# Value steps and gate chunks in a finer order, three chunks loaded in halves, and a conv bias as a 32nd tap

### Which function is being tuned?

```python
# layer 0
h = rms_norm(x, g); proj = h @ w_in
# mixer A: gelu, layer_norm of v, causal spatial gating; mixer B: three groups of dilated attention
out = einsum('brnhqk,brnkhd->brnqhd', probs, v)      # v = h @ w_v
x = x + concat([a_out, b_out]) @ w_out
x = x + (silu(rms_norm(x) @ w_gate) * (rms_norm(x) @ w_up)) @ w_down
# layer 1
c = proj[..., :512] * sigmoid(proj[..., 512:1024])
c = causal_depthwise_conv(c, conv_c_w) + conv_c_b    # 31 taps
c = silu(layer_norm(c, c_ln_g, c_ln_b))
d = gate_b * causal_depthwise_conv(gate_c * hv, conv_d_w)
x = x + concat([c, d]) @ w_out                       # and a second SwiGLU FFN
```

### What was edited?

The 16 value steps keep their first eight and then alternate between the batches so that `k` 4 and 5 end with step 12. Three chunks whose slots are freed by the value steps (the last gate chunk of the third FFN block and the two behind it) are loaded in two halves, the first halves after step 12. The gate of the first FFN block goes over four rows of group 1, four of group 2, and then in pairs of rows. Parts of the output projection's rows and the near products change places with transposes in attention; one transpose of x comes a row earlier; a `split_lo` on DVE comes ahead of a root. The conv bias is written as a 32nd column of the products, and the separate adds go.

```diff
@@ -34,7 +34,7 @@
 
-POOL_TAPS = [(2, 0), (2, 1), (3, 0), (3, 1)]
+POOL_TAPS = [(2, 0), (3, 0), (2, 1), (3, 1)]
 CHUNK = 2048
@@ -171,6 +171,7 @@
 
+IN_PARTS = range(C_F0_GATE[2][-1], C_F0_GATE[2][-1] + 3)
 FULL = {}
@@ -213,7 +214,9 @@
 BATCH = HEADS // 2
-STEPS = [(batch, k) for half in range(2) for batch in range(2) for k in range(4 * half, 4 * half + 4)]
+STEPS = [(0, 0), (0, 1), (0, 2), (0, 3), (1, 0), (1, 1), (1, 2), (1, 3), (0, 4), (1, 4), (0, 5), (1, 5), (0, 6), (0, 7), (1, 6), (1, 7)]
+HALF_FREE = STEPS.index((1, 5)) + 1
+BATCH_END = [STEPS.index((batch, KD - 1)) + 1 for batch in range(2)]
 FILLS = 2 * len(STEPS)
@@ -490,6 +493,10 @@
             return ap.rearrange("p m (i r) -> p m r i", r=CLASSES)
+
+        def bias_column(i, n):
+
+            return vecs[:, V_CB + i:V_CB + i + 1].to_broadcast([P, n])
 
@@ -558,11 +565,21 @@
                 src = w_all[CHUNK_AT[c]:CHUNK_AT[c + 1]].rearrange("(p n) -> p n", n=n)
+                if c in IN_PARTS:
+                    load(raw(c)[:, n // 2:n], src[:, n // 2:n], loaded[raw_slot(c)])
+                    return
                 if c == N_CHUNKS - 1:
...
                 load(raw(c), src, loaded[raw_slot(c)])
+
+            def first_parts():
+                sp.wait_ge(step_used, HALF_FREE)
+                for c in IN_PARTS:
+                    n = chunk_size(c)
+                    load(raw(c)[:, 0:n // 2], w_all[CHUNK_AT[c]:CHUNK_AT[c + 1]].rearrange("(p n) -> p n", n=n)[:, 0:n // 2],
+                         first_parts_loaded)
 
@@ -601,7 +618,10 @@
                 load(xres[j * G:(j + 1) * G], xres_d.rearrange("(r t) (j c) -> t j r c", r=GROUPS, j=COLS)[:, j], xres_loaded)
-            for c in range(C_OUT + RING + 1, N_CHUNKS):
+            for c in range(C_OUT + RING + 1, IN_PARTS[0]):
+                chunk(c)
+            first_parts()
+            for c in range(IN_PARTS[0], N_CHUNKS):
                 chunk(c)
@@ -676,11 +696,14 @@
                 rotate(i)
+            pool.wait_ge(norm_ready, 2)
+            for n in range(2):
+                pool.tensor_copy(taps_pool[:, n, :, C_TAPS], bias_column(2 + n, OWN // 2)).then_inc(bias_in, 1)
             pool.wait_ge(cT_ready, 1)
...
                     pool.wait_ge(taps_added, n - 1)
-                pool.tensor_tensor(taps_pool[:, n % 2], *tap_products(i, OWN // 2 * e, OWN // 2), ALU.mult)\
+                pool.tensor_tensor(taps_pool[:, n % 2, :, 0:C_TAPS], *tap_products(i, OWN // 2 * e, OWN // 2), ALU.mult)\
                     .then_inc(taps_ready, 1)
@@ -864,7 +887,7 @@
 
-                act.wait_ge(step_used, KD + 4 * (e + 1))
+                act.wait_ge(step_used, BATCH_END[e])
                 act.activation(as_slots(cat[:, 4 + 2 * e:6 + 2 * e, :]),
@@ -889,10 +912,10 @@
             prob_copy(7)
-            for s in range(4, KD + 5):
+            for s in range(4, BATCH_END[0] + 1):
                 even_fill(s)
             concat_b(0)
-            for s in range(KD + 5, len(STEPS)):
+            for s in range(BATCH_END[0] + 1, len(STEPS)):
                 even_fill(s)
@@ -959,6 +982,7 @@
             cd_scaled(sil[:, 0, :], LIN_GATE, 1, ACT.Sigmoid, (0, 1)).then_inc(cd_act, 1)
+            act.activation(taps_act[:, :, C_TAPS], bias_column(1, OWN), ACT.Copy).then_inc(bias_in, 1)
             act.wait_ge(cd_done, 1)
@@ -1304,8 +1328,8 @@
             grain(18)
+            grain(19)
             turn_kq(11)
-            grain(19)
             turn_kq(12)
@@ -1321,6 +1345,8 @@
                             pe.wait_ge(*ready)
+                        if len(banks) < GROUPS and (r, i) == (GROUPS - 1, 2):
+                            turn_x(tr, which, 0)
                         ins = wide_row(cc, ii, k + i, r, banks, x, False, i == 2)
@@ -1331,7 +1357,6 @@
                 if len(banks) < GROUPS:
-                    turn_x(tr, which, 0)
                     turn_x(tr, which, 1)
@@ -1350,13 +1375,13 @@
 
-            def gated_row(k):
+            def gated_row(k, groups=range(GROUPS)):
                 c = C_OUT + k // 2
...
                     pe.wait_ge(*raw_ready(c))
-                for r in range(GROUPS):
+                for r in groups:
                     ins = wide_row(c, k % 2, k, r, OUT, cat, k == 0, False)
-                if k % 2 == 1:
+                if k % 2 == 1 and r == GROUPS - 1:
                     ins.then_inc(chunk_done, 1)
@@ -1365,20 +1390,22 @@
             gated_row(1)
+            gated_row(2, (0,))
             score_pair(1)
-            gated_row(2)
+            gated_row(2, (1, 2))
             turn_probs(0)
             turn_probs(1)
-            gated_row(3)
+            gated_row(3, (0, 1))
             score_pair(2)
             pe.wait_ge(act_evac, len(ACT_TILES))
-            weigh_near(0)
             turn_probs(2)
             turn_probs(3)
-            weigh_near(1)
+            weigh_near(0)
             pe.wait_ge(xn_copied, 2 * CLASSES)
+            pe.wait_ge(pT_ready, BATCH)
             for s in range(len(STEPS)):
                 if s == 4:
+                    weigh_near(1)
                     pe.wait_ge(pT_ready, HEADS)
@@ -1387,6 +1414,8 @@
                     turn_probs(4 + s)
+                    if s == 0:
+                        gated_row(3, (2,))
                 elif s == 4:
@@ -1408,9 +1437,10 @@
 
-                for r in range(GROUPS):
-                    pe.wait_ge(xT_ready, r + 1)
-                    for k in range(KD):
+                for r, rows_in in ((0, range(KD)), (1, range(4)), (2, range(4)), (1, (4, 5)), (2, (4, 5)), (1, (6, 7)), (2, (6, 7))):
+                    if rows_in[0] == 0:
+                        pe.wait_ge(xT_ready, r + 1)
+                    for k in rows_in:
                         c = C_F0_GATE[0][k // 2]
@@ -1419,7 +1449,7 @@
                         turn_x(TR_X1, 0, GROUPS - 1)
-                    elif r == 1:
+                    elif r == 1 and rows_in[0] == 0:
                         mean_squares(0)
@@ -1453,6 +1483,8 @@
                 pe.wait_ge(*raw_ready(C_F0_UP[b][i]))
+                if i == 0:
+                    pe.wait_ge(first_parts_loaded, 16 * len(IN_PARTS))
                 n = F0_BLOCKS[b] // COLS
@@ -1558,7 +1590,7 @@
 
-            pe.wait_ge(conv_done, 1)
+            pe.wait_ge(taps_added, len(POOL_TAPS))
             average(c_acc, MEAN).then_inc(mean_done, 1)
@@ -1754,9 +1786,9 @@
                     link(v.bn_aggr(mv[0:Q, a, :], bn[0:Q, a, :]))
+                split_lo(9)
                 link(v.tensor_scalar(st_m[0:Q, 0:2], mv[0:Q, :, 1], EPS, None, ALU.add))
                 rsqrt(2, Q)
-                split_lo(9)
                 v.wait_ge(gmlp_loaded, 48)
@@ -1951,7 +1983,7 @@
 
-                v.tensor_tensor(taps_dve[:, 0:n], *tap_products(i, 0, n), ALU.mult).then_inc(taps_mine, 1)
+                v.tensor_tensor(taps_dve[:, 0:n, 0:C_TAPS], *tap_products(i, 0, n), ALU.mult).then_inc(taps_mine, 1)
 
@@ -1963,30 +1995,24 @@
 
-            def conv_bias(e):
-                i = slice(2 * e, 2 * e + 2)
-                b = vecs[:, V_CB + 2 * e:V_CB + 2 * e + 2].unsqueeze(2).to_broadcast([P, 2, OWN])
-                return v.tensor_tensor(c_acc[:, i, :], c_acc[:, i, :], b, ALU.add)
-
+            link(v.tensor_copy(taps_dve[:, :, C_TAPS], bias_column(0, OWN)), fence=False)
             v.wait_ge(cT_ready, 1)
...
             own_sums(0, OWN)
+            v.wait_ge(bias_in, 3)
             pool_sums(0)
...
             link(v.tensor_reduce(c_acc[:, 1, :], taps_act[:], AXX, ALU.add))
-            link(conv_bias(0))
+            pool_sums(2)
             v.wait_ge(cd_act, 3)
             scaled_product(h[:, 1, :], GC_HV, 1, sil[:, 1, :]).then_inc(y_ready, 1)
-            pool_sums(2)
             pool_sums(3)
-            v.wait_ge(taps_added, len(POOL_TAPS))
-            conv_bias(1).then_inc(conv_done, 1)
             v.wait_ge(yT_ready, 1)
...
             link(v.tensor_tensor(d_acc, d_acc, d_tap, ALU.add))
-            v.wait_ge(conv_done, 1)
+            v.wait_ge(taps_added, len(POOL_TAPS))
             v.wait_ge(mean_done, 1)
```

More of the change, by code:

```diff
@@ L310, in build @@
             with ExitStack() as conv:
-                taps_pool = alloc(conv, "taps_pool", [P, 2, OWN // 2, C_TAPS])
-                taps_act = alloc(conv, "taps_act", [P, OWN, C_TAPS])
+                taps_pool = alloc(conv, "taps_pool", [P, 2, OWN // 2, C_TAPS + 1])
+                taps_act = alloc(conv, "taps_act", [P, OWN, C_TAPS + 1])
                 cT = alloc(conv, "cT", [P, 4, Q])
@@ L323, in build @@
             with ExitStack() as conv_dve:
-                taps_dve = alloc(conv_dve, "taps_dve", [P, OWN, C_TAPS])
+                taps_dve = alloc(conv_dve, "taps_dve", [P, OWN, C_TAPS + 1])
             with ExitStack() as ffn1:
@@ L368, in build @@
             sem(n) for n in ("cd_done", "cd_act", "c_ready", "y_ready", "cT_ready", "yT_ready", "gb_ready"))
-        taps_scaled = sem("taps_scaled")
+        taps_scaled, bias_in = sem("taps_scaled"), sem("bias_in")
```

(6 more changed lines are left out.)

### What does the profiler show before the change?

One profiled execution on the slowest core, in us unless ns is written; L12 is line 12 of the kernel. 1 busy time (PEld: TensorE's weight loads), 2 busy tenths in 40 slices (PEclk: granted clock), 3 DMA queues, 4 the chain that ended last, 5 costly groups with the idle time before them and its releaser, 6 DMA issues.

```text
span 386.7 us, 9002 instructions; the slowest of 8 cores (380.7 to 386.7 us)
## 1 busy us (share of the span) xinstructions
PE 369.6 (96%) x3969; PEld 234.9 (61%) x3969; DVE 131.6 (34%) x313; ACT 108.6 (28%) x235; POOL 51.0 (13%) x81
## 2 busy tenths in 40 slices
PE   6999989999999999999999999999999899999965
PEld 6998789933687568887556654455555553334211
DVE  1886893280394454221211000100237942000000
ACT  2862832521453644222310200110308320011000
POOL 1020193035076000000000000000008300000000
PEclk9899999999999999999999999999999999999999
DMA  7999999805999999992979999999999999999994
GB/s 130 278 335 298 278 348 314 318 22 167 309 346 343 336 347 334 325 335 100 292 243 301 336 338 337 347 347 341 341 344 317 321 326 339 348 346 346 342 337 161
DMA packets 22054, 116.12 MB, mean 300 GB/s; under 512 B 3392, under 2 KB 4640, under 8 KB 11392
## 3 DMA queue, kind: packets, MB, share of 16 engines
q1 hardware_dynamic: 21728, 115.20, 90.3%
q10 hardware_dynamic: 288, 0.36, 0.3%
HBM read 115.29 MB, written 0.26 MB: 299 GB/s over the span
## 4 chain that ended last, share of the span: by engine, by line
PE 71%; DMA 11%; DVE 10%; ACT 2%; POOL 2%; issue 1%; SPq 0%; DVEq 0%; ACTq 0%; POOLq 0%
PE ps L1257 29%; DMA slots<-w_all 11%; PE ps L1502 9%; PE ps L1205 6%; PE ps L1464 4%; PE ps L1010 4%; PE ps L1021 4%; PE ps L1012 3%; PE ps L1011 3%; PE ps L1223 3%; DVE w_lo L1668 2%; POOL taps_pool L683 2%; DVE c_acc L1963 1%; DVE tiles L1704 1%; DVE st_m L1674 1%
## 5 line engine op out<-in xcount | busy, mean ns | idle before, releaser
L1257 PE MATMUL ps<-slots,xT_g 128*32 128x256 f32 x1152 | 64.2, 380 | 0.4 <-DVE xT_g L1890 0.3
L1257 PEld LDWEIGHTS ps<-slots,xT_g 128*32 128x32 f32 x1152 | 36.9, 110 | 24.9 <-issue 1.4
L1010 PE MATMUL ps<-w_hi,xg 128*128 128x512 f32 (+1 forms) x108 | 44.1, 408 | 1.2 <-DVE w_lo L1668 1.2
L1012 PE MATMUL ps<-w_lo,xg 128*128 128x512 f32 (+1 forms) x108 | 42.7, 395 | 0.0
L1011 PE MATMUL ps<-w_hi,xg 128*128 128x512 f32 (+1 forms) x108 | 42.6, 395 | 0.0
L1502 PE MATMUL ps<-slots,x3T 128*64 128x512 f32 (+1 forms) x192 | 38.8, 559 | 0.0
L683 POOL TENSOR_TENSOR taps_pool<-cT,vecs 128x992 f32<-128x992 f32 x4 | 10.6, 2672 | 167.6 <-ACT cT L965 167.6
L1257 PE MATMUL ps<-slots,cat 128*32 128x512 f32 (+1 forms) x384 | 32.4, 487 | 0.0
L1010 PEld LDWEIGHTS ps<-w_hi,xg 128*128 128x128 f32 (+1 forms) x108 | 27.2, 252 | 3.6 <-DVE w_lo L1668 1.5
L1257 PE MATMUL ps<-slots,hT 128*32 128x256 f32 x528 | 29.1, 379 | 0.0
L1012 PEld LDWEIGHTS ps<-w_lo,xg 128*128 128x128 f32 (+1 forms) x108 | 27.2, 252 | 2.4
(11 more groups left out here) (178 smaller groups left out, 399.2 us busy)
## 6 DMA issues: line engine op xcount, KB each, us to landing
slots<-w_all SPq DMA_DIRECT2D x83, 1024.0 KB, 18.7
slots<-w_all SPq DMA_DIRECT2D x16, 768.0 KB, 18.0
slots<-w_all SPq DMA_DIRECT2D x18, 512.0 KB, 19.5
xT<-xT_d SPq DMA_DIRECT2D x8, 256.0 KB, 9.1
slots<-w_all SPq DMA_DIRECT2D x8, 256.0 KB, 9.7
v<-rows_d SPq DMA_DIRECT2D x1, 512.0 KB, 11.6
xres<-xres_d SPq DMA_DIRECT2D x4, 96.0 KB, 19.1
xn<-sguw_d SPq DMA_DIRECT2D x1, 288.0 KB, 12.8
```

The lines of the kernel that those rows point to most:

```text
L1010: pe.matmul(o, x_hi, hi, start=first, stop=False)
L1012: return pe.matmul(o, x_hi, lo, start=False, stop=last)
L1257: ins = pe.matmul(o, x[:, k, G * r:G * (r + 1)], columns_of(j), start=first, stop=last, skip_group_check=True)
```

### How fast was the old version?

| | |
|---|---|
| time, median of 3 runs | 404.44 us (388.88 to 405.47) |
| the profiled execution's own time | 388.53 us |
| span of the profiled core (slowest of 8, 380.7 to 386.7 us) | 386.7 us |
| busy: PE, PEld, DVE, ACT, POOL | 369.6, 234.9, 131.6, 108.6, 51.0 us |
| weights and inputs read | 115.29 MB, 299 GB/s over the span |
| GB/s in steps of 2 us from 174 us | 381, 49, 0, 0, 57, 332 |
| GB/s in steps of 2 us from 194 us | 368, 43, 180, 352 |
| chain that ended last | PE 71%, DMA 11%, DVE 10% |
| DVE bias adds of the conv, L1969 | 0.94 us and 0.44 us |

### What did the forecast say?

The prediction took the weight stream to set the end behind 199 us; 1.8 us (row order) + 2.4 us (TensorE's arrival) = 4.2 us, taken as 4.4 us off the median, gave 400.0 us, range 382.5 to 402.5 us.

### Faster or slower?

The edit saved 1.2% of the run time.

The change makes the kernel 1.2% faster: the ratio to the kernel before is 0.988, 95% interval 0.9865 to 0.9895. The medians of six runs are 384.21 us and, before, 396.66 us, but half of the runs before and one of the six after fell in a disturbed state some 16 to 18 us longer, so the ratio is taken from the others, which lie between 388.07 and 388.88 us before and between 383.74 and 384.87 us after. The profiled execution took 384.87 us.

The account below looks back on a forecast made before the run.

Parts of the forecast that it names:

- What bounds the kernel: Behind 199 us the weight stream sets the end; its restart after running dry at 196 us, about 3 us, counts.
- TensorE's arrival: Ahead of the first gate chunk: attention fillers give about 1.3 us, the earlier split most of 1.2 us; together 2.4 us.
- The gate's row order: First FFN gate: stopping groups 1 and 2 after four rows each frees the first chunk 1.8 us earlier.
- The halves: Stream's first hole, from 176 us: 3.4 us of loads now fit, but it runs dry earlier before the second.
- The conv bias: Before c_acc, wait 1.4 us: about 1.0 us saved, only lengthening TensorE's wait where the stream sets the end.
- The sum of the terms: Whole kernel: 1.8 + 2.4 = 4.2 us by the stream, taken as 4.4 us, about 1.1%.
- The base: Earlier kernel's times, 388.88 to 405.47 us: 4.4 us off the median gives 400.0 us, off the fastest 384.5 us.

### Why was the prediction right on the gain and wrong on the time?

**What bounds the kernel: right, and it is the main cause.** The prediction said that behind the second hole of the weight stream nothing stops it, so that only the moment of its restart counts. The last 59 MB took 175.2 us before and 175.9 us after (mean of eight cores), and the moment with 60 MB left moved from 201.0 to 195.9 us. The kernel is 1.2% faster (ratio 0.988, interval 0.9865 to 0.9895, 384.2 us) because this restart comes 5.1 us earlier, of which 4.4 us are left at the last megabyte. The restart waits for TensorE to release the first chunk of the first FFN gate, and that comes earlier for two reasons, below: TensorE arrives earlier, and it reads that chunk's rows sooner. The variants bear it out in order, if not in size: with this lead at 5.1, 4.4, 3.7 and 2.3 us (the changed kernel; the chunks loaded whole again; the gate's old row order; attention's old order with the split behind the root) the ratios are worth 4.7, 4.1, 3.4 and 0.8 us. The variant with the separate bias adds falls out of this order, with a lead of 5.8 us and 3.6 us by its wide ratio.

**TensorE's arrival: right in kind, sized too small.** The prediction put the work moved into TensorE's idle time in attention at 1.3 us and the split of a weight piece, moved ahead of a root on VectorE, at most of TensorE's 1.2 us wait for it: 2.4 us together. In the traces the value steps of attention end 3.4 us earlier, and this includes 1.9 us at the mark behind the split; of the rest 0.4 us came up to the output projection's first rows and 1.1 us in attention. Part of the 1.9 us is scatter: four traces with the same code up to there have that mark between 57.3 and 58.1 us. With attention's order and the split put back, the kernel took 387.5 us, ratio 0.998: nearly the whole change was gone. On the kernel before, on another chip, these two alone gave 0.9946, and the split alone, one moved line, 0.9970 (interval 0.9947 to 0.9992).

**The gate's row order: right, and sized a little too large.** Forecast was 1.8 us, from the time of four rows that no longer stand between the last group of tokens and the first gate chunk. With the order put back the kernel took 385.7 us, ratio 0.9913, which makes it 1.3 us.

**The halves: right in the main.** Three chunks are loaded in two halves, the first ones in the first hole. The prediction counted their 3.4 us as nothing, since the stream would only run dry earlier before the second hole. With the chunks whole again the kernel took 384.6 us, ratio 0.9894, so they are worth 0.14% or 0.5 us, which the two intervals don't separate from nothing. The stream's lead over the kernel before, behind the first hole, was 7.2 us with halves and 3.1 us without, and behind the second 5.1 and 4.4 us. This is the part of the change that looks largest in the profile: the first hole went from 7 to about 2 us.

**The conv bias: the wait was right, what hangs on it was missed.** The prediction said that the wait of 1.4 us for the conv's sums would shrink by 1.0 us and that this only lengthens TensorE's wait for the stream. The 1.4 us wait went, and on cores at full clock 0.7 us of it were left at the last down projection (169.9 us behind the gate before, 169.3 us after). The prediction had nothing on the clock: in the kernel before, the granted clock fell to 0.50 for some 7 us behind this wait on three of the eight cores, and the last down projection started 172.6 us behind the gate there. With the bias column no core shows this fall. It was absorbed too, but only just: the slack of 5.3 us that the prediction counted on was read on one core, and on the tightest of the eight it was 1.3 us. Whether the change of the conv gains time at the end stays open; with the adds back the ratio is 0.9908, interval 0.9874 to 0.9941, which holds nothing as well as over 2 us.

**The sum of the terms: right in total, in part by luck.** 1.8 + 2.4 = 4.2 us by the stream, taken as 4.4 us or 1.1%, where the last 0.2 us had no source; measured are 1.2%, 4.7 us of 388.5. The arrival was 1.0 us larger than forecast, the row order 0.5 us smaller, the halves gave perhaps 0.5 us, and 0.7 us of the lead were lost while the stream ran.

**The base: wrong, and this is the step that failed.** The prediction took its 4.4 us off the median of three times that spread from 388.88 to 405.47 us, and so gave 400.0 us, with 384.5 us only as the other end. Five of the six times of the changed kernel lie between 383.74 and 384.87 us, the median is 384.21 us; three more times of the kernel before are 388.07, 388.65 and 404.74 us, again in two clusters with nothing at 400. The profiled execution at 388.53 us lay beside the fastest of the three times, not beside the median, and all figures of the sum were read from it. The sum held for that execution; its result should have been 388.5 - 4.4 = 384.1 us. The range, 382.5 to 402.5 us, held the measured time only because it was made wide enough for both clusters.

### What carries over to other kernels?

When a stream of loads is saturated up to the end, find its last hole and ask which release ends it: what moves that release counts, and filling an earlier hole widened the later one here (a lead of 7.2 us was 5.1 us behind it). An engine's wait far ahead of a load-bound end is then not harmless, if that engine releases the buffer: with attention's old order and the split put back, 387.5 us instead of 384.2. Read the slack that is to absorb a cost on every core: 5.3 us on the one shown were 1.3 us on another. And a saving that was read from a profile is taken off the time of the profiled execution, not off a median of other runs.

### What did the runs show of the hardware?

TensorE's granted clock fell to 0.50 for 3 to 7 us behind a wait of 1.4 us in the conv, on 14 of the 32 cores in the four traces of kernels with the separate bias adds, and on none of the 32 in the four traces of kernels with the bias as a 32nd column, where this wait is gone. The wait (1.4 us, once 0.9 us) is on every core of the first four, so it does not decide by itself which core falls. The fall cost the kernel before some 3 us on its three cores, twice the wait itself.

A core's stream rate goes with its neighbour's. In the kernel before, core 0 and core 1 in turn, windows in the usual columns (us, busy of the engines, clock, DMA share, GB/s). Core 0:

```profile
188.00:190.00 2.00, 2.00 (x40) 1.20 (x40) 0.48 (x2) 1.79 (x3) 0.00 (x0) 1.00 1.00 255
192.00:194.00 2.00, 2.00 (x40) 1.17 (x36) 0.37 (x1) 0.00 (x0) 0.00 (x0) 1.00 1.01 415
...
196.00:198.00 2.00, 2.00 (x44) 1.23 (x40) 1.65 (x12) 0.00 (x0) 0.00 (x0) 1.00 0.12 45
```

Core 1:

```profile
188.00:190.00 2.00, 2.00 (x40) 1.21 (x42) 0.42 (x1) 0.00 (x0) 0.00 (x0) 1.00 0.85 286
192.00:194.00 2.00, 2.00 (x44) 1.20 (x40) 1.65 (x12) 0.00 (x0) 0.00 (x0) 1.00 0.14 16
...
196.00:198.00 2.00, 2.00 (x44) 1.22 (x40) 0.00 (x0) 0.72 (x2) 0.00 (x0) 1.00 0.97 410
```

While core 1 is in its second hole (16 GB/s), core 0 loads at 415 GB/s; when core 0 is in its own (45 GB/s), core 1 loads at 410 GB/s. Each core's windows count from its own first instruction, so two cores can be shifted against each other, and single windows scatter. Over all eight traces, in windows of 1 us from 172 to 206 us in which a core loads under 60 GB/s, its neighbour (0 and 1, 2 and 3, and so on) loads at 361 GB/s in the mean and the other six at 334 GB/s, windows under 150 GB/s left out. With both streaming over a long time a core gets 337 GB/s. The prediction took one rate for all stretches.

The Trainium skill, HBM Reference, section Specifications (TRN2), says that the two cores of a domain share its bandwidth, about 358 GB/s for each while both stream and about 425 GB/s for one alone. The rows are near this, 6% under it at 337 GB/s and at 410 to 415 GB/s in the best windows. So a hole is not all loss, since the neighbour uses part of it; that this explains the 4.4 us left of a lead of 5.1 us was not tried.
